# A decoder trunk on one core: two turns of queries and keys put into one group

**Profiler page.** How to read it: one execution, slowest core, us unless ns; L and a number is a source line. 1 busy time by engine, 2 the same in 40 slices (tenths; PEclk the granted TensorE clock), 3 DMA queues, 4 the chain that set the end, 5 groups by cost and what they waited for, 6 DMA issues and landing times.

```text
span 829.5 us, 11237 instructions
## 1 busy us (share of the span) xinstructions
PE 819.2 (99%) x4305; PEld 684.4 (83%) x4305; DVE 535.7 (65%) x783; ACT 435.9 (53%) x622; POOL 55.4 (7%) x105
## 2 busy tenths in 40 slices
PE   9999999999999999999999999999999999999996
PEld 5888888888888888888889788878888888888885
DVE  7655656475776667566767656564686767576764
ACT  4667767654455344434448667666445544435431
POOL 0022230000000000000000414100000000000000
PEclk9999999999999999999999999999999999999999
DMA  8854443566448655654437543437754675656401
GB/s 296 273 192 140 140 141 127 179 227 216 139 152 303 206 185 171 216 190 152 153 110 251 177 151 113 144 103 250 243 190 149 207 252 165 224 169 202 169 37 51
DMA packets 93500, 148.33 MB, mean 179 GB/s; under 512 B 3460, under 2 KB 54916, under 8 KB 93448
## 3 DMA queue, kind: packets, MB, share of 16 engines
q1 hardware_dynamic: 93448, 147.62, 54.2%
HBM read 146.56 MB, written 1.05 MB: 178 GB/s over the span
## 4 chain that ended last, share of the span: by engine, by line
PE 95%; DVE 1%; DMA 1%; issue 1%; ACT 1%; SPq 1%; POOL 0%; POOLq 0%; DVEq 0%; ACTq 0%
PE bank L1438 62%; PE bank L1464 16%; PE bank L1467 8%; PE bank L1572 1%; PE bank L1562 1%; PE bank L1550 1%; PE bank L1481 1%; DMA raw<-in_w_in 1%; PE bank L1526 1%; PE bank L1491 1%; PE bank L1418 1%; DVE w_lo L1137 0%; DVE x L1278 0%; SPq L855 0%; SPq L851 0%
## 5 line engine op out<-in xcount | busy, mean ns | idle before, releaser
L1137 DVE TENSOR_TENSOR w_lo<-raw,w_hi 128x2048 fp32r<-128x2048 f32 (+5 forms) x182 | 310.1, 1714 | 94.3 <-ACT w_hi L990 93.9
L1438 PE MATMUL bank<-w_hi,act_parts 128*128 128x512 f32 (+2 forms) x1120 | 349.9, 384 | 0.7 <-DVE w_lo L1137 0.6
L990 ACT CAST w_hi<-raw 128x2048 fp32r<-128x2048 f32 (+3 forms) x140 | 253.5, 1812 | 104.9 <-PE bank L1467 56.8
L1438 PEld LDWEIGHTS bank<-w_hi,act_parts 128*128 128x128 f32 x1120 | 207.6, 188 | 39.7 <-issue 3.0
L1438 PE MATMUL bank<-w_lo,act_parts 128*128 128x512 f32 (+2 forms) x560 | 211.4, 378 | 0.0
L1464 PE MATMUL bank<-act_parts,w_hi 128*128 128x512 f32 x576 | 140.4, 391 | 0.0
L1464 PEld LDWEIGHTS bank<-act_parts,w_hi 128*128 128x128 f32 x576 | 105.7, 188 | 20.4
L1438 PEld LDWEIGHTS bank<-w_lo,act_parts 128*128 128x128 f32 x560 | 105.4, 188 | 16.9 <-issue 0.2
L1438 PE MATMUL bank<-w_hi,y_hi 128*128 128x512 f32 x240 | 94.9, 395 | 0.0
L1438 PE MATMUL bank<-w_lo,y_hi 128*128 128x512 f32 x240 | 93.6, 390 | 0.0
L1438 PE MATMUL bank<-w_hi,y_lo 128*128 128x512 f32 x240 | 93.5, 390 | 0.0
(11 more groups left out here) (135 smaller groups left out, 564.7 us busy)
## 6 DMA issues: line engine op xcount, KB each, us to landing
raw<-in_w_in SPq DMA_DIRECT2D x42, 1024.0 KB, 5.1
raw<-in_w_gate SPq DMA_DIRECT2D x44, 512.0 KB, 4.0
raw<-in_w_up SPq DMA_DIRECT2D x44, 512.0 KB, 5.1
raw<-in_w_down SPq DMA_DIRECT2D x22, 1024.0 KB, 4.9
raw<-in_w_o SPq DMA_DIRECT2D x8, 1024.0 KB, 5.1
raw<-in_w_in SPq DMA_DIRECT2D x8, 768.0 KB, 4.6
raw<-in_w_pa SPq DMA_DIRECT2D x4, 768.0 KB, 4.5
raw<-in_w_pc SPq DMA_DIRECT2D x4, 768.0 KB, 4.5
```

The source lines that it names most:

```text
L990: act.copy(weights(w_hi, i, HI_SLOTS), weights(raw, i, RAW_SLOTS)).then_inc(hi_done, 1)
L1137: dve.tensor_tensor(weights(w_lo, i, HI_SLOTS)[:, cols], weights(raw, i, RAW_SLOTS)[:, cols], weights(w_hi, i, HI_SLOTS)[:, cols].bitcast( ...
L1438: ins = pe.matmul(bank[use[0]][:, 0:width], a, w[:, k, c0:c0 + width], start=start and k == 0 and p == 0, stop=stop and k == nk - 1 and p ...
```

**Old kernel.**

| | before |
|---|---|
| median of 3 runs | 831.04 us (830.87 to 831.71) |
| profiled execution | 831.25 us |
| its span | 829.5 us |
| TensorE busy | 819.2 us (99%) |
| VectorE busy | 535.7 us (65%) |
| ScalarE busy | 435.9 us (53%) |
| GpSimd busy | 55.4 us (7%) |
| mean granted TensorE clock | 0.998 |

**Task.**

```
def _mixer(x, w_in, b_f, w_pa, w_pb, w_pc, w_o):
    hcat = jnp.einsum('bsd,de->bse', x, w_in)
    qa, ka, va, fa, qb, kb, vb, qc, kc, vc, g = jnp.split(hcat, offsets, axis=-1)
    ya = _fox_attention(_heads(qa, FOX_HEADS), _heads(ka, FOX_HEADS), _heads(va, FOX_HEADS), fa + b_f)
    yb = _dilated_attention(_rope(_heads(qb, DIL_Q_HEADS), pos), _rope(_heads(kb, DIL_KV_HEADS), pos),
                            _heads(vb, DIL_KV_HEADS))
    yc = _moba_attention(_rope(_heads(qc, MOBA_HEADS), pos), _rope(_heads(kc, MOBA_HEADS), pos),
                         _heads(vc, MOBA_HEADS))
    gates = jax.nn.sigmoid(g.astype(jnp.float32)).reshape(bsz, s, N_BRANCH, D_MODEL)
    merged = (gates[:, :, 0] * (ya @ w_pa) + gates[:, :, 1] * (yb @ w_pb) + gates[:, :, 2] * (yc @ w_pc))
    return merged @ w_o
...
    for l in range(DEPTH):
        mix = _mixer(x, w_in[l], b_f[l], w_pa[l], w_pb[l], w_pc[l], w_o[l])
        x = _layer_norm(DN_ALPHA * x + mix, ln1_g[l], ln1_b[l])
        ffn = _swiglu(x, w_gate[l], w_up[l], w_down[l])
        x = _layer_norm(DN_ALPHA * x + ffn, ln2_g[l], ln2_b[l])
```

**Patch.** The entry for the first tile of a late group (c above 2) starts its countdown at 3 in place of 2; that of the second tile stays at 2.

```
                     ev["bank"] = aux_bank()
                     qk_last[ev["b"]] = ev["bank"]
                     plan.append(("turn_qk", ev))
-                later.append([2 if c > 2 else 1, turn_qk])
+                later.append([(3 if t < TT - 1 else 2) if c > 2 else 1, turn_qk])
```

**Effect.** About level: a run takes 0.22% more time than it did.

The changed kernel takes 832.93 us (median of 12 runs, 832.72 to 833.53), against 830.99 us before in the same comparison (12 runs, 830.81 to 831.71). The ratio is 1.0022, with a 95% interval of 1.0015 to 1.0030: 1.94 us slower. The prediction was 832.9 us. The change is clearly not free; whether it passes the prediction's own line of 0.2% isn't settled, as the interval begins at 1.0015.

The account below looks back on a forecast made before the run. TensorE, busy 819.2 of 829.5 us, was taken to bound the kernel. The terms summed as 2.1 - 0.2 - 0.1 = +1.8 to 1.9 us, from 831.04 to 832.9 us; range 832.0 to 834.0 us.

Parts of the forecast that it names:

- Term 3, the bank: Second turn of group 6, each layer: waits for a bank VectorE's third reduction empties; 1.07 us a layer, 2.1 us lost.
- Term 1, the visits: First turns of groups 3 to 5, back to back with the second: 0.2 us saved in all, 0 to 0.4 open.
- Term 2, the rotation: First turn of group 3, layer 1: its wait for GpSimd's rotation goes; 0.1 us saved once, at most 0.33.
- (A): Second turn of group 6: bank wait hidden, bank free 1.71 us after scores begin; 830.3 to 830.7 us; chance 0.12.
- (B): Second turn of group 6: VectorE late behind GpSimd's additions, turn starts 2.35 us late; +4.4 us, 835.4 us; chance 0.10.
- (C): Turns of groups 3 to 6: the change doesn't alter their order; excluded by the entry's count, no chance given.

Follow-up runs that it names:

- groups 3 to 5 alone: The change for groups 3 to 5 only, group 6 keeping its two separate turns, against the kernel before: 830.58 us, ratio 0.9995.
- the fifth run: The whole change, with VectorE subtracting the whole weight piece at once ahead of unit 7's tick, against the kernel before: 836.14 us, ratio 1.0065.

**Why the prediction held.**

**Term 3, the bank,** carried the sign and nearly all of the size, and the runs show it by itself: alone it is +2.43 us, one reduction more adds 0.77 us, another bank takes it away. Its working held step by step. Scores to third reduction was read as 2.73 us from a later unit; it is 100.91 - 98.18 = 2.73 us. VectorE waits for the scores, as forecast, by 0.20 us. What was too small is the restart: 0.05 us, taken from a wait for GpSimd in the earlier trace rows, where GpSimd's step ended at 460.51 + 0.32 = 460.83 us and the turn began at 460.88; here the matmul starts 101.06 - 100.91 = 0.15 us after the reduction's end. GpSimd's row of before:

```profile
460.51 0.32 POOL L940 TENSOR_TENSOR stages<-rope_cos,rope_sin 128x64 f32<-128x64 f32 x1
```

From unit 6's scores to the value products the layer takes 103.73 - 92.22 = 11.51 us, where it took 102.92 - 92.56 = 10.36 us: +1.15 us where 1.07 was the forecast, in both layers. The two rows of before, and the two of after:

```profile
92.56 1.22 PE L1550 MATMUL bank<-qk_parts 64*128 64x128 f32 x18
...
102.92 0.87 PE L1572 MATMUL bank<-prob_t_squares,values 128*64 128x256 f32 x8
```

```profile
92.22 1.22 PE L1550 MATMUL bank<-qk_parts 64*128 64x128 f32 x18
...
103.73 0.87 PE L1572 MATMUL bank<-prob_t_squares,values 128*64 128x256 f32 x8
```

**Term 1, the visits,** was sized at 0.2 us and is 0.3 to 0.4, up to the upper bound. The rows after that answer to the earlier trace rows:

```profile
71.09 0.60 PE L1562 MATMUL bank<-tables,shared 128*128 128x128 f32 x4
71.53 1.04 PE L1491 MATMUL bank<-tables,stages 128*128 128x128 f32 x8
...
77.87 0.38 PE L1562 MATMUL bank<-tables,shared 128*128 128x128 f32 x2
```

From 71.53 to 77.87 are 6.34 us with 8 transposes, where 5.92 us held 4: four more in a row cost 0.42 us and not 0.44. In the trace of the change the stretches of groups 3, 4 and 5, from one tick's scores to the next tick's transposes, are 0.09, 0.07 and 0.04 us shorter than before in layer 0, and 0.07 and 0.05 us for groups 4 and 5 in layer 1: 0.41 us, if group 3 gains the same in both layers. In the trace of groups 3 to 5 alone layer 0 repeats this, but group 4 in layer 1 gains nothing. The last group's turns gain nothing either, as counted: with the other bank, unit 6's scores to the value products take the 10.36 us of before, in both layers. A difference of two durations that are rounded to 0.01 us, taken six times over, was the weak step; it was named as open from 0 to 0.4.

**Term 2, the rotation,** is gone as forecast. The stretch with group 3's turns in layer 1, before and after:

```profile
457.61 0.37 PE L1533 MATMUL bank<-cum_row,pick 64*128 64x384 f32 x2
...
470.08 0.38 PE L1562 MATMUL bank<-tables,shared 128*128 128x128 f32 x2
```

```profile
459.00 0.37 PE L1533 MATMUL bank<-cum_row,pick 64*128 64x384 f32 x2
...
471.27 0.38 PE L1562 MATMUL bank<-tables,shared 128*128 128x128 f32 x2
```

It is 0.20 us shorter (12.27 for 12.47 us) where layer 0's is 0.09, so the wait had cost 0.11 us of the 0.33 us printed. By the trace of groups 3 to 5 alone, where the stretch is 0.28 us shorter, it is 0.19.

**The sum** by the trace is 2 x 1.15 - 0.41 - 0.11 = +1.78 us; predicted were 1.8 to 1.9, and the medians say 1.94. That the two errors of 0.2 us (restart, visits) cancel is luck. The profiled execution of after, 833.53 us, is the longest of its 12; some 0.5 us of its distance to the one before lie outside the changed stage and are put down to that execution.

**The rivals.** (A) fell: the bank came 2.73 us after the scores, not 1.71. (B) didn't happen by itself, for the reason given; its condition, VectorE late, was made in the fifth run and cost as much as VectorE was late and more. (C) was excluded by the order of the turns in the trace. The case that the prediction lacked is the fall of the clock behind a longer stand; the change is short of it, as none of its 12 runs shows such a step.

**What to carry to other kernels.**

When an operation is moved in an in-order plan whose buffers rotate, count the takings again: the move changes which earlier user each one waits for, also of operations that the edit doesn't touch, and one of the new partners may be a reader that has barely begun. To find out whether an order or a buffer costs the time, keep the order and give that one use another buffer; here it turned +1.9 us into -0.6 us, which can't be told from no change. And size the wait from a place in the trace where the reader stands waiting for the writer, not from the place in question, where it is late for reasons that the change removes.

**What the runs showed of the hardware.**

The granted clock of TensorE, which was 1.00 in every stretch around the tick in before and after, fell to 0.53 for most of 3.17 us behind a stand of 1.80 us, in one layer of an execution and not in the other, with the same work; what decides between them isn't shown. Waits of 0.96 and 1.36 us were not followed by it in the profiles taken, and the runs of each of those kernels lie within 1.2 us of each other, less than the 1.54 us that one fall cost. So a stand of 1.80 us can cost 1.80 + 1.54 = 3.34 us, nearly twice its length.
